# Sharing the low parts of the first moving sums between VectorE and GpSimd, and reordering additions, a copy and splits, in a feed-forward block

**Profile.** How to read it: one execution, slowest core, us unless ns; L and a number is a source line. 1 busy time by engine, 2 the same in 40 slices (tenths; PEclk the granted TensorE clock), 3 DMA queues, 4 the chain that set the end, 5 groups by cost and what they waited for, 6 DMA issues and landing times. The chain is left out here.

```text
span 3358.2 us, 60972 instructions
## 1 busy us (share of the span) xinstructions
PE 3116.3 (93%) x24826; PEld 2866.0 (85%) x24826; DVE 2157.7 (64%) x3139; ACT 1280.0 (38%) x2377; POOL 1616.4 (48%) x1196
## 2 busy tenths in 40 slices
PE   7999998899999999999989999979899999998997
PEld 5988975688989999888988898648798899997886
DVE  5396464564587777766576855545628777777666
ACT  3244144234434444433243441532424344443332
POOL 3222120214578888667443212002237888886663
PEclk9999998799999999999999999978999999999998
DMA  5633231202212222522255322330031222226322
GB/s 189 191 113 110 81 121 43 85 3 76 72 53 82 76 74 75 179 96 81 76 178 160 110 73 89 100 120 9 24 94 51 72 72 77 72 73 210 100 63 76
DMA packets 194975, 310.50 MB, mean 92 GB/s; under 512 B 38213, under 2 KB 125509, under 8 KB 191625
## 3 DMA queue, kind: packets, MB, share of 16 engines
q1 hardware_dynamic: 192616, 303.46, 27.4%
q10 hardware_dynamic: 2080, 3.15, 0.3%
HBM read 214.24 MB, written 89.82 MB: 91 GB/s over the span
## 5 line engine op out<-in xcount | busy, mean ns | idle before, releaser
L2588 PE MATMUL PS<-t_highs,block_high 128*128 128x288 f32 x1528 | 454.5, 297 | 24.6 <-ACT kept_sum_b L2822 22.9
L2592 PE MATMUL PS<-t_highs,block_low 128*128 128x288 f32 x1528 | 454.2, 297 | 0.0
L260 POOL TENSOR_TENSOR w_split<-w_full,w_split 128x1024 fp32r<-128x1024 f32 (+1 forms) x76 | 191.5, 2521 | 536.0 <-ACT w_split L252 536.0
L265 PE MATMUL PS<-h_split,w_split 128*128 128x384 f32 x1152 | 410.7, 356 | 23.5 <-PEq L198 11.2
L2590 PE MATMUL PS<-h_split,block_high 128*128 128x288 f32 x1404 | 414.8, 295 | 0.0
L267 PE MATMUL PS<-h_split,w_split 128*128 128x384 f32 x1152 | 391.0, 339 | 0.0
L266 PE MATMUL PS<-h_split,w_split 128*128 128x384 f32 x1152 | 389.9, 338 | 0.0
L2588 PE MATMUL PS<-h_split,block_high 128*128 128x288 f32 x1212 | 362.8, 299 | 1.2 <-ACT kept_sum_c L2822 1.0
L2592 PE MATMUL PS<-h_split,block_low 128*128 128x288 f32 x1212 | 357.0, 295 | 0.0
L2590 PE MATMUL PS<-x_lows,block_high 128*128 128x288 f32 x1168 | 346.3, 296 | 0.0
L2588 PEld LDWEIGHTS PS<-t_highs,block_high 128*128 128x128 f32 x1528 | 289.9, 190 | 28.0 <-issue 27.9
(11 more groups left out here) (521 smaller groups left out, 7938.2 us busy)
## 6 DMA issues: line engine op xcount, KB each, us to landing
raw<-in_w_up SPq DMA_DIRECT2D x120, 256.0 KB, 2.8
act_keep<-ffn_up SPq DMA_DIRECT2D x44, 576.0 KB, 2.8
w_full<-in_w_in SPq DMA_DIRECT2D x40, 512.0 KB, 3.4
kq_keep<-split_rows SPq DMA_DIRECT2D x128, 128.0 KB, 2.4
kq_row<-kq_keep SPq DMA_DIRECT2D x32, 512.0 KB, 4.1
x<-x_keep SPq DMA_DIRECT2D x2, 4608.0 KB, 16.9
x_keep<-x SPq DMA_DIRECT2D x16, 576.0 KB, 5.4
raw<-in_w_down SPq DMA_DIRECT2D x48, 192.0 KB, 3.0
```

Source lines behind the costliest of these rows:

```text
L260: pool.tensor_tensor(ws[:, slot_of(n), 1, 0:w], wf[:, n % WSLOTS, 0:w], ws[:, slot_of(n), 0, 0:w].bitcast(F32), ALU.subtract).then_inc(w_l ...
L265: pe.matmul(out, w_hi, a_hi, start=first, stop=False)
L2588: pe.matmul(out[:, j], w_hi[i][:, w], moving(t, s, 0, k, cols), start=FRESH[i] and k == 0, stop=False, skip_group_check=True)
L2592: mm = pe.matmul(out[:, j], w_lo[i][:, w], moving(t, s, 0, k, cols), start=False, stop=k == inner(s) - 1, skip_group_check=True)
```

**Old kernel.**

- median of three runs: 3361.0 us (3360.71 to 3363.1)
- profiled execution, its own time: 3360.01 us
- its span: 3358.2 us
- TensorE busy: 3116.3 us (93%)
- VectorE busy: 2157.7 us (64%)
- ScalarE busy: 1280.0 us (38%)
- GpSimd busy: 1616.4 us (48%)
- layer one, 925 to 1030 us (up pairs 0 to 3): TensorE waits for kept_sum_b / kept_sum_c: 4.6 us, longest 4.3 / 4.3 us
- layer one, 1030 to 1395 us (up pairs): TensorE waits: none listed
- layer one, 1395 to 1425 us (first down pair): waits for kept_sum_c: 6.3 us
- layer one, 1395 to 1700 us: waits for kept_sum_b: 7.7 us in 4 waits

**Computes.**

```python
def _convffn(h, buf, w_up, conv_w, w_down):
    a = jnp.einsum('bld,df->blf', h, w_up)          # 1024 -> 2 x 2816
    a, buf_new = _causal_dwconv(a, buf, conv_w)     # width 3
    gate, up = jnp.split(a, 2, axis=-1)
    return jnp.einsum('blf,fd->bld', jax.nn.silu(gate) * up, w_down), buf_new
...
x = x + f
```

**Modification.** In the up projection the low part of each moving sum is made half by VectorE and half by GpSimd (two of four blocks each): T1, T2 and T3 in pairs 0, 1 and 2 (VectorE behind its second addition), T4 in pair 4. Each sum is used whole for as long as its low part isn't there, so S2 in pair 1, S3 in pair 2 and A22 in pair 3 are now whole products. In the down pairs VectorE's additions of a pair stand ahead of the low parts of T1, T2 and B22 and of the last convolution, with T1's between the first and the second addition, and ScalarE's third copy stands ahead of the split of the next pair's S1; the last SiLU stands behind that copy.

```diff
-            WHOLE = {0: (S1, S2, S3, A22), 1: (S3, A22), 2: (A22,)}
+            WHOLE = {0: (S1, S2, S3, A22), 1: (S2, S3, A22), 2: (S3, A22), 3: (A22,)}
...
@@ TensorE
                                 if s < UPS:
-                                    if t < B11 and s in (1, 2, 3):
-                                        pe.wait_ge(rdy[t], 1)
+                                    if t < B11 and s == t + 1:
+                                        pe.wait_ge(rdy[t], 2)
...
@@ GpSimd
-                    def low_of_sum(t, s):
-                        pool.wait_ge(pdn, 7 * s + MOVING.index(t) + 1)
+                    def low_of_sum(t):
+                        pool.wait_ge(pdn, 7 * t + MOVING.index(t) + 1)
                         pool.wait_ge(chi[t], 1)
-                        for k in range(HK):
+                        if t == T2:
+                            pool.wait_ge(csum[T4], 1)
+                        for k in range(HK // 2):
...
                         low_of(s, A11)
                         sum_of(s, S1)
+                        if s == 5:
+                            low_of_sum(T4)
...
-                        if s in (2, 3):
-                            low_of_sum((T3, T4)[s - 2], s - 1)
+                        if s in (1, 2, 3):
+                            low_of_sum((T1, T2, T3)[s - 1])
                         low_of(s, A22)
@@ ScalarE
-                        if s == UPS + 1:
-                            gate(FF_TILES - 1)
-                        elif 1 <= s < UPS:
+                        if 1 <= s < UPS:
                             gate(s + 1)
...
-                        if behind and after != 0:
+                        if behind and s < UPS:
                             high_of(n, S1)
...
                         keep_sum(s, 2)
-                        if behind and after == 0:
+                        if s == UPS + 1:
+                            gate(FF_TILES - 1)
+                        if behind and s >= UPS:
                             high_of(n, S1)
@@ VectorE
-                            for k in range(HK):
+                            for k in range(HK // 2, HK):
                                 ins = dve.tensor_tensor(x_rows(xr, t)[:, k], ...
...
                     for s in range(UPS - 1):
-                        if s == 0:
-                            low_of_sum(T1, 0)
-                            low_of_sum(T2, 0)
                         upper_right(s)
+                        if s == 4:
+                            low_of_sum(T4, 3)
                         lower_right(s)
+                        if s < 3:
+                            low_of_sum((T1, T2, T3)[s], s)
                         upper_left(s)
...
                     s = UPS
+                    upper_right(s)
                     low_of_sum(T1, s)
+                    lower_right(s)
                     low_of_sum(T2, s)
-                    gate_taps, up_taps = (later_taps(FF_TILES - 1, up) for up in range(2))
-                    upper_right(s)
-                    next(gate_taps)
-                    lower_right(s)
-                    next(gate_taps)
                     upper_left(s)
-                    next(up_taps)
                     lower_left(s)
-                    next(up_taps)
+                    convolve(FF_TILES - 1, 0)
+                    convolve(FF_TILES - 1, 1)
                     for s in range(UPS + 1, PAIRS):
-                        if s == UPS + 1:
-                            product(FF_TILES - 1)
-                        if step == 0:
-                            low_of_sum(T1, s)
-                            low_of_sum(T2, s)
-                        elif step == 2:
+                        if step == 2:
                             low_of_sum(T4, s - 1)
...
                         upper_right(s)
-                        if step == 1:
-                            low_of_rows((s - UPS) // HK)
+                        if s == UPS + 1:
+                            product(FF_TILES - 1)
+                        if step == 0:
+                            low_of_sum(T1, s)
                         if g is not None:
                             t2_sum(g)
                         lower_right(s)
+                        if step == 0:
+                            low_of_sum(T2, s)
                         if step == 1:
+                            low_of_rows((s - UPS) // HK)
                             low_of_sum(T3, s)
```

More of the change, by code:

```diff
@@ L2268, in x_out @@
                 return x[:, (s - UPS) % HK + HK * p, HALF * j:HALF * (j + 1)]
-            WHOLE = {0: (S1, S2, S3, A22), 1: (S3, A22), 2: (A22,)}
+            WHOLE = {0: (S1, S2, S3, A22), 1: (S2, S3, A22), 2: (S3, A22), 3: (A22,)}
+            SECOND = ((S4, S3, A12, A22),) * GROUPS
             for g in range(GROUPS):
                 WHOLE[UPS + HK * g] = (A11, S1, S2, S4, S3, A12, A22)
-                WHOLE[UPS + HK * g + 1] = (S4, S3, A12, A22)
+                WHOLE[UPS + HK * g + 1] = SECOND[g]
             def whole(s, i):
@@ L2559, in _ @@
                                 if s < UPS:
-                                    if t < B11 and s in (1, 2, 3):
-                                        pe.wait_ge(rdy[t], 1)
+                                    if t < B11 and s == t + 1:
+                                        pe.wait_ge(rdy[t], 2)
                                 elif (s - UPS) % HK in (1, 2):
-                                    pe.wait_ge(rdy[t], (s - UPS) // HK + (2 if t < B11 else 1))
+                                    pe.wait_ge(rdy[t], (s - UPS) // HK + (3 if t < B11 else 1))
                             if i == 0:
```

**Predicted.** The prediction took TensorE to bound the feed-forward stages, standing still only for banks of partial sums. Its terms, 8.6 + 8.6 + 9 + 11 - 3.5 - 5 = 28.7 us off 3361.0, gave about 3332 us, range 3322 to 3346.

**Outcome.** The edit saved 0.54% of the run time.

The changed kernel took 3344.95 us (median of 4 runs, 3341.56 to 3346.98) beside 3362.05 us for the kernel before in the same comparison: a ratio of 0.9946, with a 95% interval of 0.9929 to 0.9963. The span of the profiled execution fell from 3358.2 to 3339.8 us.

A forecast was written before the change was run, and what follows sets the result against it.

The forecast's parts named there:

- The two waits go, 8.6 us each over both layers: Up pairs 0 and 3: TensorE's waits for kept_sum_c and kept_sum_b go, 8.6 us each over both layers.
- Three more whole products a layer cost 3.5 us in all: TensorE: two whole products take about 7.5 us, one in three parts 3.2, so six more whole ones cost about 3.5.
- VectorE, with 3 us more in four pairs, has little slack: Pairs 0, 1, 2 and 4: some 3 us more each on VectorE; 5 us taken with the later border groups' wait.
- The first down pair gains 9 of 13.3 us: First down pair: T2's low part and one convolution tap leave the path ahead of the addition; 9 of 13.3 us gained.
- The copy of kept_sum_b ahead of a split frees 11 us in the down pairs: Down pairs: the copy no longer waits behind the next S1's split, 7.7 and about 6 us by layer, 11 counted.
- T1's low part between the additions may cost up to 0.9 us at the later borders: Later border groups: T1's low part ahead of the second addition may leave up to 0.9 us of wait.
- The path to the other side: VectorE stops TensorE in each pair: Pairs 0 to 4: VectorE's late additions stop TensorE, down-pair waits return, about 3364 us; within 0.2% given 0.07, slower 0.03.

**Why the prediction was right on the time, and where its sum was not.**

The forecast was faster, 3332 us, within 3322 to 3346; measured were 3344.95 us, a ratio of 0.9946 (0.9929 to 0.9963). The direction held and the time lies near the slow end of the range: 17 us were gained where 28.7 were summed. The two stages of the sum were wrong in opposite ways: the up pairs gave 17.4 us where it had 13.7 at most (8.6 + 8.6 - 3.5), the down pairs 1.9 where it had 20 less a part of 5. That the time still fell into the range, 1 us from its end, is in part luck: the slow clock, which no term held, gave back some 10 us (an estimate: four waits, about 2.4 us behind each, as worked out below).

**The main cause of the gain: two waits of TensorE in the up pairs, and the slow clock behind each.** The 20 up pairs fell by 8.87 us in layer one and 8.51 in layer two, 17.4 us together. With the up part of the change alone the up pairs took the same 455.9 and 456.2 us, and the time was 0.9961 (0.9944 to 0.9979) of that before; with the down part alone it was 0.9993 (0.9975 to 1.001). One wait, 4.31 us in pair 0 of each layer, came from 11.95 us of low parts that VectorE made ahead of an addition; the other, 4.31 and 3.36 us in pair 3, from 9.02 us that GpSimd spent on one low part ahead of a block sum. With T4's low part alone moved and shared the second went and the first stayed; with T1's and T2's alone moved behind the additions the first went and the second stayed.

- *The two waits go, 8.6 us each over both layers.* Right, and too small. Pair 0 became 6.81 us shorter and pair 3 5.41 in layer one, though each had waited 4.31. The step left out the clock: behind each wait TensorE ran some 5 us at a granted clock of 0.50 (1.2 instead of 2.4 GHz), so that a whole product took 6.40 us and not 4.04. Half of 5 us, about 2.4, belongs to the price of each wait (an estimate from the granted clock of those stretches). The Trainium skill says in "TensorE: Matmul & The Clock Gate", Part 1, that the array's clock is gated to half when the engine has been idle; the trace agrees, with 0.50 after the waits and 1.00 in the same places once they were gone.
- *Three more whole products a layer cost 3.5 us in all.* About right: the pair that got one more and has no waits became 0.70 us longer, so six cost about 4.2 us (an estimate from that pair).
- *VectorE, with 3 us more in four pairs, has little slack; 5 us were taken for this and the later borders.* Right in the up pairs: 0.53, 0.78 and 1.24 us of new small waits a layer. That VectorE has little slack is shown by the run in which it made the low parts of T1 and T2 whole: T2's four blocks took 7.37 us in pair 1, and 3.8 us of waits came back in pair 2.
- *The first down pair gains 9 of 13.3 us.* Its wait fell from 6.28 and 7.06 to 2.83 and 3.15 us, 7.4 in all. The mechanism was right, and in time the pair gave more than was summed, 4.47 and 6.44 us: the 5 us behind the wait ran at 0.50 before, and at 0.66 in layer one and 1.00 in layer two after.
- *The copy of kept_sum_b ahead of a split frees 11 us in the down pairs.* **This is the step that failed.** The waits meant, in pairs 22, 26 and 30, did go, 14.0 us of them, and pairs 26 and 30 became 2.4 and 3.9 us shorter in each layer. But the down pairs as a whole fell by only 0.82 and 1.08 us: pair 27 became 4.9 and 5.1 us longer, pairs 21 to 23 together 1.5 and 2.8. The forecast counted a removed wait as gained time without asking which engine comes next. In pairs 23 and 27, where the next group's moving sums are made, it was GpSimd: in three of these four pairs of the two layers TensorE now ended the pair's first product 2.1 us before GpSimd had finished the low part of that pair's own lower right block (before the change GpSimd was 0.5 us ahead), the next weight load waited in the queue for that buffer, and the load of the B11 rows, a moving operand of the pairs to come, stood behind it. In pair 27 of layer one it went out 2.6 us late and TensorE stood 4.07 us. Kept_sum_b in pairs 23 and 27 cost 10.4 us in both layers, 0.74 before. With the B11 load put ahead in the queue these waits fell to 5.1 us, pair 27 by 3.2 and 3.6 us and the down pairs by 4.0 and 3.4, which shows the mechanism; the rest is the transfer of 6.4 us and the cast.
- *T1's low part between the additions may cost up to 0.9 us at the later borders.* It cost 1.53 us, four times, because the piece took 4.0 us there (2.55 us for its larger part) while VectorE had been idle for 7.70 us just ahead of the addition. With the low parts ahead of both additions again these waits were gone and pairs 24 and 28 took 1.77 us less each. The same order was a gain in the first down pair, where VectorE stood idle for 6.84 us ahead of the last new sum and the additions came right behind it, and a loss in the two later groups, where the same low parts fitted into VectorE's idle time ahead of the additions.
- *The path to the other side: VectorE stops TensorE in each pair.* Not seen in the up pairs beyond the small waits above. In the down pairs a part of it came true: VectorE's later additions cost 2.17 and 1.63 us for kept_sum_a in pair 22, besides the 1.53 us four times.

What decides whether TensorE waits in pair 23 was not isolated by a run, but the traces say where it hangs. Four kernels have the new order of the down pairs (the full change, its down part alone, and the full change with the low parts or the B11 load moved), with two layers each. In four of these eight TensorE stood 2.15 to 2.17 us for kept_sum_a in pair 22, the granted clock over the next 5 us was 0.66, the pair took 20.8 us, GpSimd's low part in pair 23 was done 0.6 us before the end of that pair's first product, and kept_sum_b cost 0.97 us at most. In the other four it stood 1.53 to 1.63 us, the clock was 1.00, pair 22 took 18.7 us, the low part came 2.1 us after the first product, and kept_sum_b cost 1.92 to 3.16 us. In the changed kernel layer one is of the first kind and layer two of the second (windows behind the wait of pair 22):

```profile
1435.60:1440.60 5.00, 5.00 (x27) 0.66 0.28 66
3072.00:3077.00 5.00, 5.00 (x38) 1.00 0.07 18
```

Pairs 22 and 23 together took 38.7 and 38.8 us, so what the slow stretch cost in the one, the missing wait gave back in the other. What decides which of the two stands pair 22 gets stays open.

**What to carry to other kernels.**

A wait of the bounding engine is worth its length plus what the engine loses when it starts again; look at the granted clock behind it before pricing it. Before counting a wait as gained, look for the engine that ends last once it is gone: here GpSimd's chain and a load queued behind a buffer took the time back within one pair. Work of a helper engine belongs where that engine is idle and nobody waits for what follows, so the same reordering can be right in the first group and wrong in the next.

**What of the hardware was not expected.**

The clock fell after single waits in an otherwise busy stage: 0.50 for 4.7 to 5.2 us after 4.31 and 6.28 us of standing still, while TensorE was busy without a break again. After the shorter waits that the change left (2.83 us in the first down pair, 4.07 us in pair 27) the stretch of 5 us behind them had a mean of 0.66. The length of the wait alone doesn't say it: in layer two of the changed kernel waits of 3.15 and 3.16 us (pairs 20 and 23) were followed by 5 us at 1.00, and before the change waits of the same 2.49 us were followed by 1.00 in pair 26 and by 0.66 in pair 30, in both layers.

```profile
1404.50:1409.50 5.00, 5.00 (x15) 0.66 0.31 105
1538.60:1543.60 5.00, 4.97 (x26) 0.66 0.00 0
```

These are windows of the changed kernel. The low parts took very different times on VectorE by what GpSimd did: one block of 128 x 576 took 744 ns at best and 1843 at worst.

```profile
L3090 DVE TENSOR_TENSOR x_lows<-x,t_highs x16: 744/1282/1843, 949.5 to 2680.2; 128x576 fp32r<-128x576 f32 x16
```

This is the view of the tile `x_lows` in the changed kernel (min/median/max in ns). T1's and T2's blocks, which began while GpSimd stood idle, took 744 to 748 ns each (T1's two 1.42 us in all). T3's and T4's, beside GpSimd's block sums and low parts nearly all the time, took 1816 to 1843 (T4's two 3.61 us). The Trainium skill says in "SBUF — State Buffer", Who interferes with whom, that a VectorE instruction with two SBUF inputs contends with a GpSimd instruction that reads SBUF; the two sets of times agree with that, and no run changed GpSimd's work alone.
